# A feed-forward whose eight up groups all keep the rows stationary, with the up products three groups ahead of the down products

### What is the reference?

```python
h2 = rmsnorm(x, g_mlp)
x = x + jnp.square(jax.nn.relu(h2 @ w_up)) @ w_down   # x 256x1024, w_up 1024x4096, w_down 4096x1024, f32
```

### What was edited?

All eight up groups keep the rows stationary and send their squares through HBM. The order becomes up 0, up 1, up 2, down 0, up 3, down 1, ..., up 7, down 5, down 6, down 7. In the step `i` of this list ScalarE and VectorE take up again the squares of the up group of step `i - 2`: VectorE turns the blocks after the remainder of the step's first piece, and takes the remainder of the squares after that of the step's second piece. There are two buffers in HBM in place of one.

```diff
+UP_AHEAD = 3
+MLP_STEPS = [("up", f) for f in range(UP_AHEAD)]
+for f in range(F_GROUPS):
+    MLP_STEPS += [("down", f)] + ([("up", f + UP_AHEAD)] if f + UP_AHEAD < F_GROUPS else [])
...
+                    for c in range(2):
+                        if kind == "down":
+                            load(square_piece(ins["w_down"][l, f * COLS:(f + 1) * COLS, :], c, 0))
+                        else:
+                            load(square_piece(ins["w_up"][l], f, c))
+                        if c == 0 and i >= 4 and MLP_STEPS[i - 4][0] == "up":
+                            fetch_up(l, MLP_STEPS[i - 4][1])
+                    if i >= 3 and MLP_STEPS[i - 3][0] == "up":
+                        store_up(l, MLP_STEPS[i - 3][1])
+                fetch_up(l, F_GROUPS - 1)
...
             def mlp_up(l, f):
...
+                tokens_out(l * USES + USE_UP + f, l * PIECES + UP_PIECE[f], 2, hT_hi, hT_lo,
+                           turn=PHASES * l + MLP_PHASE if f == 0 else None)
...
             def mlp_down(l, f):
-                pe.wait_ge(up_lo, 2 * (l * F_GROUPS + f + 1))
+                pe.wait_ge(up_lo, l * F_GROUPS + f + 1)
...
             def up_rows_out(l, f):
-                act.wait_ge(up_lo, 2 * (l * F_GROUPS + f))
+                if f >= 2:
+                    act.wait_ge(up_lo, l * F_GROUPS + (f if f >= UP_AHEAD else f - 1))
...
+                for i, (kind, f) in enumerate(MLP_STEPS):
+                    step(p + PIECE_MLP + 2 * i)
+                    if i >= 2 and MLP_STEPS[i - 2][0] == "up":
+                        up_rows_upper(l, MLP_STEPS[i - 2][1])
+                    if l < DEPTH - 1 or i < len(MLP_STEPS) - 1:
+                        step(p + PIECE_MLP + 2 * i + 1)
+                    if kind == "up":
+                        up_rows_out(l, f)
...
-                for f in range(F_GROUPS - 1):
-                    step(p + DOWN_PIECE[f])
-                    step(p + DOWN_PIECE[f] + 1)
...
-                    if f + 2 < F_GROUPS:
-                        up_rows_turn(l, f + 1)
-                        step(p + UP_PIECE[f + 2])
-                        up_rows_lower(l, f + 1)
-                        step(p + UP_PIECE[f + 2] + 1)
...
+                for i, (kind, f) in enumerate(MLP_STEPS[:-1]):
+                    step(p + PIECE_MLP + 2 * i)
+                    moved = MLP_STEPS[i - 2] if i >= 2 else None
+                    if moved is not None and moved[0] == "up":
+                        up_rows_turn(l, moved[1])
+                    step(p + PIECE_MLP + 2 * i + 1)
+                    if moved is not None and moved[0] == "up":
+                        up_rows_lower(l, moved[1])
+                    if kind == "up":
+                        up_rows_square(l, f)
+                    if l == DEPTH - 1 and i >= UP_AHEAD and i - UP_AHEAD < 10:
+                        state_angles(i - UP_AHEAD)
```

More of the change, by code:

```diff
@@ L23 @@
 F_GROUPS = FF // COLS
[L24 to L27, removed]
+MOVES = 2 + F_GROUPS
+STORES = 2 * T + F_GROUPS
 HEAD = 64
@@ L77 @@
 PIECE_MLP = PIECE_O + 4
-UP_PIECE = [PIECE_MLP] + [PIECE_MLP + 4 * f - 2 for f in range(1, F_GROUPS)]
-DOWN_PIECE = [PIECE_MLP + 4 + 4 * f for f in range(F_GROUPS - 1)] + [PIECE_MLP + 4 * F_GROUPS - 2]
+UP_AHEAD = 3
+MLP_STEPS = [("up", f) for f in range(UP_AHEAD)]
+for f in range(F_GROUPS):
+    MLP_STEPS += [("down", f)] + ([("up", f + UP_AHEAD)] if f + UP_AHEAD < F_GROUPS else [])
+UP_PIECE = [PIECE_MLP + 2 * MLP_STEPS.index(("up", f)) for f in range(F_GROUPS)]
+DOWN_PIECE = [PIECE_MLP + 2 * MLP_STEPS.index(("down", f)) for f in range(F_GROUPS)]
 ARENA = 19968
@@ L342, in build_program @@
         relu_buf = area(16384, 2, 512)
-        sq_buf = area(17408, 2, 512)
         u_rows = area(18432, T, 512)
@@ L346, in build_program @@
         u_turned = area(16384, HALF, SEQ)
-        u_bounce = nc.dram_tensor("u_bounce", [T * P, COLS], F32, kind="Internal").ap()
+        u_bounce = [nc.dram_tensor(f"u_bounce{i}", [T * P, COLS], F32, kind="Internal").ap() for i in range(2)]
         s5_cos = area(0, S5_TILES, SEQ)
@@ L413, in build_program @@
         TILE_T = [[bank[:, i, :] for i in (6, 7)], [bank[:, i, :] for i in (3, 4)]]
-        UP = [bank[:, i, :] for i in (0, 1, 6, 7)]
-        UP_PAIR = [bank[:, 2 * i:2 * i + 2, :] for i in (0, 3)]
         ROWS_T = [bank[:, i, :] for i in (6, 7, 3, 4)]
@@ L499, in build_program @@
         up_half = sem("up_half")
-        up_sq = sem("up_sq")
         up_hi = sem("up_hi")
@@ L608, in last_piece @@
             return O_OUT_PIECE + 2 * (n - O_OUT_USE) + 1
-        def feature_uses(l, f):
-            return FEATURE_GROUPS * l + (f > 0)
         def stat_count(n, t):
@@ L801, in store_up @@
                     sp.wait_ge(out_free[t], l * USES + USE_UP + g + 1)
-                store_rows(u_bounce.rearrange("(t p) n -> p t n", p=P), u_rows, rows_stored)
+                store_rows(u_bounce[g % 2].rearrange("(t p) n -> p t n", p=P), u_rows, rows_stored)
             def fetch_up(l, g):
[L806 to L811, removed]
+                sp.wait_ge(rows_stored, 16 * (STORES * l + 2 * T + g + 1))
+                sp.wait_ge(blocks_turned, MOVES * l + 2 + g)
+                fetch_blocks(u_moved, u_bounce[g % 2], row_blocks)
             def row_blocks_piece(w, c, half):
@@ L831, in _ @@
                     load(square_piece(ins["w_out"][l], c, 1))
-                for f in range(-2, F_GROUPS):
-                    if l == DEPTH - 1 and f == 0:
+                for i, (kind, f) in enumerate(MLP_STEPS):
+                    if l == DEPTH - 1 and i == 2:
                         for t in range(T):
@@ L1509, in _ @@
                 turn_rows(x, lambda t: out_free[t], lambda t, i: l * USES + USE_O + i // 2 + 1)
[L1510 to L1513, removed]
+                for kind, f in MLP_STEPS:
+                    if kind == "up":
+                        mlp_up(l, f)
+                    elif l == DEPTH - 1 and f == F_GROUPS - 1:
                         mlp_last(l)
@@ L1516, in _ @@
                         mlp_down(l, f)
[L1517 to L1520, removed]
             mixer_first(0, E_USE, E_PIECE)
@@ L1853, in group_out @@
                              between=(lambda: step(l * PIECES + 2 * GB0 + 1)) if g == GB0 else None)
-            def mlp_upper(l, f):
-                if f:
-                    act.wait_ge(up_lo, 2 * (l * F_GROUPS + f))
[L1859 to L1867, removed]
             def up_rows_out(l, f):
-                act.wait_ge(up_lo, 2 * (l * F_GROUPS + f))
+                if f >= 2:
+                    act.wait_ge(up_lo, l * F_GROUPS + (f if f >= UP_AHEAD else f - 1))
                 for t in range(T):
@@ L1876, in up_rows_upper @@
             def up_rows_upper(l, f):
-                act.wait_ge(blocks_turned, MOVES * l + 2 + f)
+                act.wait_ge(blocks_turned, MOVES * l + 2 + f + 1)
                 if f >= 2:
@@ L1881, in up_rows_upper @@
                 k = (f % 2) * HALF
-                act.activation(uT_hi[:, k:k + HALF, :], u_turned, copy).then_inc(up_hi, 2)
+                act.activation(uT_hi[:, k:k + HALF, :], u_turned, copy).then_inc(up_hi, 1)
             for l in range(DEPTH):
@@ L1919, in _ @@
                         squares(2 * l + 1, t, c)
[L1920 to L1924, removed]
-                    step(p + DOWN_PIECE[f])
-                    if l < DEPTH - 1 or f < F_GROUPS - 1:
-                        step(p + DOWN_PIECE[f] + 1)
-                    if l == DEPTH - 1 and f in (F_GROUPS - 3, F_GROUPS - 2):
+                for i, (kind, f) in enumerate(MLP_STEPS):
+                    step(p + PIECE_MLP + 2 * i)
[5 more added lines that the diff above has]
+                        up_rows_out(l, f)
+                    elif l == DEPTH - 1 and f in (F_GROUPS - 3, F_GROUPS - 2):
                         act.wait_ge(s5_angles, 2)
@@ L1931, in _ @@
                         act.activation(table, table, ACT.Sin, scale=TWO_PI).then_inc(s5_tables, 1)
-                    if f + 2 < F_GROUPS:
-                        step(p + UP_PIECE[f + 2])
-                        up_rows_upper(l, f + 1)
-                        step(p + UP_PIECE[f + 2] + 1)
-                    if f + 2 < F_GROUPS:
-                        (up_rows_out if f + 2 < F_GROUPS - 1 else mlp_upper)(l, f + 2)
                 if l < DEPTH - 1:
@@ L2350, in gated @@
                                          op0=ALU.add, op1=ALU.mult).then_inc(out_free[t], 1)
-            def mlp_square(l, f):
-                n = l * USES + USE_UP + f
-                for b in range(2):
-                    m = 2 * (l * F_GROUPS + f) + b
-                    dve.wait_ge(up_half, m + 1)
-                    u = relu_buf[:, b, :]
-                    halves = u.rearrange("p (j t) -> p j t", j=2)
-                    dve.tensor_tensor(halves, UP_PAIR[b][:, :, 0:SEQ], halves, ALU.add).then_inc(out_free[b], 1)
-                    dve.wait_ge(out_free[b], n + 1)
```

(46 more changed lines are left out.)

### Where does the old version spend its time?

The page is one execution under the profiler, slowest core; times in us unless marked ns, Lnnn a source line. Parts: engine busy times, 40 slices in busy tenths (PEclk is TensorE's granted clock), DMA queues, the critical chain, the costliest instruction groups (busy, mean ns, idle before and its releaser), DMA issues.

```text
span 984.0 us, 12962 instructions
## 1 busy us (share of the span) xinstructions
PE 976.9 (99%) x5274; PEld 820.5 (83%) x5274; DVE 737.9 (75%) x829; ACT 502.8 (51%) x597; POOL 131.5 (13%) x101
## 2 busy tenths in 40 slices
PE   9999999999999999999999999999999999999997
PEld 8888888888888888888888888888887899799696
DVE  5878886776565666678787777878877778789984
ACT  5656553454444455455563454444378464644252
POOL 0000000000000000000000030000000149269720
PEclk9999999999999999999999999999999999999999
DMA  9887796657887764697796668778864957445451
GB/s 361 300 277 278 235 277 201 211 172 226 260 261 228 222 227 137 192 304 246 234 282 216 210 187 287 216 214 253 244 228 143 296 187 252 143 168 155 113 193 43
DMA packets 134522, 218.47 MB, mean 222 GB/s; under 512 B 11328, under 2 KB 44096, under 8 KB 134208
## 3 DMA queue, kind: packets, MB, share of 16 engines
q1 hardware_dynamic: 134464, 217.66, 69.7%
HBM read 196.17 MB, written 19.14 MB: 219 GB/s over the span
## 4 chain that ended last, share of the span: by engine, by line
PE 99%; DVE 0%; ACT 0%; issue 0%; POOL 0%; DVEq 0%; ACTq 0%
PE bank L946 15%; PE bank L948 15%; PE bank L949 15%; PE bank L969 12%; PE bank L973 11%; PE bank L980 11%; PE bank L1309 3%; PE bank L1313 1%; PE bank L1626 1%; PE bank L1084 1%; PE bank L1434 1%; PE bank L1397 1%; PE bank L1061 1%; PE bank L1174 1%; PE bank L1613 1%; PE bank L971 1%
## 5 line engine op out<-in xcount | busy, mean ns | idle before, releaser
L2131 DVE TENSOR_TENSOR w_lo<-raw,w_hi 128x2048 fp32r<-128x2048 f32 (+1 forms) x78 | 178.4, 2291 | 72.6 <-ACT w_hi L1714 72.5
L2131 DVE TENSOR_TENSOR w_lo<-arena,w_hi 128x2048 fp32r<-128x2048 f32 (+1 forms) x79 | 181.3, 2304 | 49.7 <-ACT w_hi L1714 49.4
L1714 ACT ACTIVATE w_hi<-raw 128x2048 fp32r<-128x2048 f32 (+1 forms) x83 | 157.0, 1891 | 84.8 <-PE bank L949 72.0
L1714 ACT ACTIVATE w_hi<-arena 128x2048 fp32r<-128x2048 f32 (+1 forms) x79 | 149.5, 1892 | 91.1 <-PE bank L949 85.4
L946 PE MATMUL bank<-w_hi,hT 128*128 128x512 f32 (+1 forms) x336 | 129.3, 385 | 0.0
L949 PE MATMUL bank<-w_hi,hT 128*128 128x512 f32 (+1 forms) x320 | 122.8, 384 | 0.0
L948 PE MATMUL bank<-w_lo,hT 128*128 128x512 f32 (+1 forms) x320 | 122.8, 384 | 0.0
L969 PE MATMUL bank<-w_hi,hT 128*128 128x512 f32 (+1 forms) x304 | 116.8, 386 | 0.0
L973 PE MATMUL bank<-w_hi,hT 128*128 128x512 f32 (+1 forms) x304 | 116.2, 384 | 0.0
L2896 POOL TENSOR_TENSOR rstd<-mean,const 128x1 f32<-128x1 f32 (+1 forms) x16 | 9.1, 577 | 619.8 <-DVE mean L2140 452.0
L946 PE MATMUL bank<-w_hi,uT_hi 128*128 128x512 f32 x208 | 81.0, 389 | 0.0
(11 more groups left out here) (350 smaller groups left out, 1809.3 us busy)
## 6 DMA issues: line engine op xcount, KB each, us to landing
arena<-in_w_in SPq DMA_DIRECT2D x21, 1024.0 KB, 5.5
raw<-in_w_in SPq DMA_DIRECT2D x20, 1024.0 KB, 6.7
arena<-in_w_up SPq DMA_DIRECT2D x16, 1024.0 KB, 6.6
raw<-in_w_up SPq DMA_DIRECT2D x16, 1024.0 KB, 6.0
arena<-in_w_down SPq DMA_DIRECT2D x16, 1024.0 KB, 5.2
raw<-in_w_down SPq DMA_DIRECT2D x16, 1024.0 KB, 5.6
u_bounce<-arena SPq DMA_DIRECT2D x12, 512.0 KB, 4.9
arena<-u_bounce SPq DMA_DIRECT2D x48, 128.0 KB, 5.7
```

The costliest lines, as they stand in the source:

```text
L1714: act.activation(w_hi[:, p % SPLIT_RING, :, 0:n], raw_at(p)[:, :, 0:n], copy).then_inc(hi_ready, 1)
L2131: dve.tensor_tensor(w_lo[:, s, :, 0:n], raw_at(p)[:, :, 0:n], w_hi[:, s, :, 0:n].bitcast(F32), ALU.subtract).then_inc(lo_ready, 1)
```

### What were the times without the change?

| what | value |
|---|---|
| time, median of 3 | 985.03 us (985.02 to 986.42) |
| profiled execution: time, span | 985.84 us, 984.0 us |
| TensorE busy | 976.9 us (99%), granted clock 1.00 |
| VectorE busy, ScalarE busy | 737.9 us (75%), 502.8 us (51%) |
| chain that ended last | PE 99% |
| longest idle of TensorE before an instruction | 1.0 us (L1075), 0.2 us (L1359) |
| up group 0 of the first layer on TensorE | 202.66 to 214.33 us of the span |
| ScalarE taking one 128x512 row tile out of the bank (L1874) | 0.60 us |
| rows stored to HBM, one issue | 512 KB, 4.9 us to landing |
| blocks fetched from HBM, one of four issues | 128 KB, 5.7 us to landing |

### Did it help?

New time over old: 1.0174, so slower.

| | before | after |
|---|---|---|
| time, median | 985.38 us (985.02 to 986.42, 6 runs) | 1002.95 us (1000.85 to 1003.65, 6 runs) |
| ratio, 95% interval | | 1.0174 (1.0161 to 1.0187) |
| profiled execution's span, granted clock | 984.0 us, 1.000 | 1001.1 us, 0.994 |
| TensorE busy | 976.9 us (99%) | 980.3 us (98%) |
| VectorE busy | 737.9 us | 738.1 us |

What follows compares the result with a forecast made beforehand. TensorE was taken to bound the kernel: 985.0 us, less 2.1 us for shorter up groups, plus 8.4 us of new waits in two layers, gave 991.3 us; the forecast was 991.0 us, range 987.0 to 996.0 us.

Steps and rivals of the forecast that it cites:

- the mechanism for the first layer: Feed-forward steps taking up squares: the engines' new order is a chain longer than TensorE's group, so TensorE waits.
- TensorE bounds the feed-forward: Feed-forward: TensorE never waits there, so only its groups' length and any new wait can move the time.
- The four up groups with stationary weights: Feed-forward up groups: if all become 10.88 us, two layers save 2 x (0.25 + 0.79) = 2.1 us.
- The chain of a step: Steps of up 2 and down 6: 11.9 us, 12.5 with handovers, against 10.88 us; TensorE waits 1.6 us.
- a handover between engines: Within the step's chain: some 0.1 us between engines, raising 11.9 us to 12.5 us.
- a late fetch: At down 7: the fetch may also come late, as the turn already waited for it; wait taken as 2.0 us.
- Both layers pay the same: Feed-forward of both layers: waits of 2.2 us at down 0 and 2.0 us at down 7 each, 8.4 us together.
- Down 7 in the second layer: Feed-forward's down 7, as in either layer: TensorE waits 2.0 us for the squares of up 7, turned during down 6.
- A wait costs what it lasts: Feed-forward sum: TensorE's new waits enter at their own length, 8.4 us for two layers, with no further term.
- The way to a faster kernel: Two early turns overlap the splits, TensorE never waits, 2.1 us kept: 982.9 us; faster by over 0.2% had chance 0.07.

### Why was the prediction wrong?

The time was forecast as 991.0 us, in a range of 987.0 to 996.0 us; it is 1002.95 us against 985.38 us. The direction was right, and so was the mechanism for the first layer. The second layer was taken to lose as much as the first, and lost seven times as much.

**The main cause.** In each step that takes up squares again, VectorE takes their remainder behind the remainder of the second weight piece, though TensorE wants it first. With the two exchanged, and nothing else changed, the kernel took 988.40 us instead of 1002.95 us: 14.6 of the 17.6 us. Most of the rest belongs to the sine tables on ScalarE: with six loads issued later too the kernel took 987.78 us, and with most of the tables left out as well 984.92 us.

- *TensorE bounds the feed-forward, so only new waits or shorter groups count.* Right but for the clock: the loss is waits, and a lowered clock behind two of them.
- *The four up groups with stationary weights become shorter by 1.0 us in a layer, 2.1 us in all.* Right for the first layer: with the order put right it took 175.85 us against 176.84 us. In the second layer no run was shorter by it, as waits took it up: with the order put right, six loads issued later and most of the sine tables left out, its feed-forward took 178.53 us, against 178.42 us before.
- *The chain of a step takes 12.5 us where a step takes 10.88 us, so down 0 waits 2.2 us and down 7 2.0 us.* Right in kind, too large in size: in the first layer the trace shows 1.45 and 1.03 us idle, 1.6 and 1.2 us from start to start, 2.8 us where 4.2 us was forecast. The chain took 11.75 us from its first split on: a handover between engines cost 0.03 us and not 0.1 us, and an engine's next instruction started some 0.08 us before the one ahead ended. The blocks had landed in time, so nothing was added for a late fetch.
- *Both layers pay the same: 2 x 4.2 = 8.4 us.* This step failed. The first layer's feed-forward became 2.1 us longer, the second layer's 15.4 us. In the second one VectorE also makes the angles of a later stage's state space, ScalarE its two sine tables, and six further loads go out at the start. With the new order VectorE idles 2.93 us in every step that takes up squares again, in both layers; with the angles on top, its way from turn to turn (squares, store, a weight load that waits for VectorE itself, fetch, turn) took 23.6 us, while TensorE needs one such pair of groups every 21.76 us. TensorE therefore waited twice for weight remainders (2.2 and 1.6 us). With nearly all of the angles left out, those waits were gone, the second layer's feed-forward took 185.55 instead of 193.78 us, and the kernel 994.56 us: the angles make 8.2 of the 15.4 us.
- *Down 7 in the second layer.* It waited 4.1 us, not 2.0. A sine table of 3.6 us (739.89) runs on ScalarE right ahead of the first split of down 6's step (743.41), which heads the chain of that step; before, an up group lay between that table and down 6. The angles have a part in it: without nearly all of them the wait was 2.3 us, with the table at the same place.
- *A wait costs what it lasts*, as the sum takes it. A term was missing: behind waits of 2.2 and 4.1 us TensorE ran at a granted clock of 0.50 for 3.3 and 5.2 us, which cost 4.1 us in sum.
- *The way to a faster kernel, 982.9 us, if the early turns overlap and TensorE never waits.* It did not come about. With the order put right, the loads later and most of the sine tables left out, the kernel took 984.92 us, within 0.1% of the kernel before.

What the six loads did is a side matter: with them issued four steps later, the wait of 1.9 us at up 2 went, but five waits of 1.1 to 1.5 us for weight remainders stood in place of two, and the time stayed at 1002.80 us. Not tried: the changed kernel with only the sine tables left out, so their share of the 15.4 us stays open.

### What carries over to other kernels?

In an engine that works through its list in program order, put what TensorE wants next ahead of what it wants later, and look for idle time in front of an instruction whose successor is ready. When a loop runs in two places, add up the other work of the helping engines in each place: an engine that is busy 75% of the whole span can still have a period longer than TensorE's in one stage. And a fetch queued behind a load that waits for the same engine closes a ring, whose period is read from the distance of two like rows.

### What did the runs show of the hardware that was not expected?

In the changed kernel, waits of 1.0 to 1.9 us in the feed-forward left TensorE's granted clock at 1.00. After the wait of 2.2 us TensorE ran on for 1.0 us at 0.98 and then for 3.3 us at 0.50; after the one of 4.1 us it ran at 0.50 for 5.2 us. So 6.3 us of waiting cost 4.1 us more, in a kernel whose TensorE is busy 98% of the span.

The length of a wait does not tell by itself whether the clock falls. With nearly all of the angles left out, up 2 of the second layer waited 1.96 us, and behind it the clock was 0.50 from 602.3 to 604.7 us, where after 1.86 us at the same place in the changed kernel it stayed at 1.00. With the squares' remainder taken first, TensorE waited 2.05 us at the end of the second layer, and the clock stayed at 1.00 behind it in the profiled execution.
